# RWKV-7 chunk solve: the next chunk's token transposes in two pieces, set between the products of the triangular inverse

### What does this kernel compute?

```python
def rwkv7_scan(r, w, kk, kka, k, v, s0):
    def step(S, inp):
        r_t, w_t, kk_t, kka_t, k_t, v_t = inp
        sa = jnp.einsum('bzhvk,bzhk->bzhv', S, -kk_t)
        S = S * w_t[..., None, :] + sa[..., None] * kka_t[..., None, :] + v_t[..., None] * k_t[..., None, :]
        return S, jnp.einsum('bzhvk,bzhk->bzhv', S, r_t)
    ...
    s_fin, ys = lax.scan(step, s0, xs)
```

### Which lines change?

Three things are changed in the order of the work; no instruction is added or taken away. TensorE's transposes were one part behind level 5, ahead of Z. They become part 2 (alpha and kappa, 8 transposes, between Z and G) and part 3 (beta and the values, with the small rk products, between G and H). VectorE's preparation is cut behind alpha: the turning of dx into XT now comes before rho, beta and rk, and the copies of the transposed values move behind the addition of H. ScalarE's copies of the transposed values move from ahead of the Z copies to behind the copies of G.

```diff
@@ rwkv_tensor, prep
-                else:
-
-                    s = c % 2
+                elif part == 2:
+
                     until(pe, l, "alpha", c + 1)
-                    until(pe, l, "beta", c + 1)
                     until(pe, l, "kappa", c + 1)
-                    until(pe, l, "rk", c + 1)
                     until(pe, l, "decays", c + 1)
                     until(pe, l, "p_inv", c + 1)
                     for d in range(2):
                         for ft in range(2):
-                            q = 2 * d + ft
-                            at = slice(q * P, (q + 1) * P)
-                            pe.transpose(PS[:, 0, at], E[s][:, d, ft, 0, :], ident[:])
+                            at = slice((2 * d + ft) * P, (2 * d + ft + 1) * P)
+                            pe.transpose(PS[:, 0, at], E[c % 2][:, d, ft, 0, :], ident[:])
+                            pe.transpose(PS[:, 2, at], kd[:, d, ft, :], ident[:])
+                else:
+
+                    until(pe, l, "beta", c + 1)
+                    until(pe, l, "rk", c + 1)
+                    for d in range(2):
+                        for ft in range(2):
+                            at = slice((2 * d + ft) * P, (2 * d + ft + 1) * P)
                             pe.transpose(PS[:, 1, at], ab[:, d, ft, :], ident[:])
-                            pe.transpose(PS[:, 2, at], kd[:, d, ft, :], ident[:])
@@ rwkv_tensor, solve
-                    if c + 1 < NT and lv in (3, 5):
-                        prep(c + 1, (3, 5).index(lv) + 1)
+                    if c + 1 < NT and lv == 3:
+                        prep(c + 1, 1)
...
                     group(5 + 2 * d, P, lambda h: XT[d][:, h, :], lambda h: R[s][d][:, h, :])\
                         .then_inc(S[f"dx_mm{d}"].sem, 1)
-                if c == NL:
+                if c + 1 < NT:
+                    prep(c + 1, 2)
+                else:
                     beside(4)
...
                             mm.then_inc(S[f"t1_mm{d}"].sem, 1)
-                if c == NL:
+                if c + 1 < NT:
+                    prep(c + 1, 3)
+                else:
                     beside(5)
@@ rwkv_scalar, solve
                 diagonal(c)
-                if c + 1 < NT:
-                    prep(c + 1, 2)
...
                     a_.activation(Zs[d][b, :, :].rearrange("p h t -> p (h t)"), PS[b, 4 + 2 * d, :], ACT.Copy)\
                         .then_inc(S[f"t1{d}"].sem, 1)
-                if c == NL:
+                if c + 1 < NT:
+                    prep(c + 1, 2)
+                else:
                     beside(5)
                     beside(6)
@@ rwkv_vector, prep
                     v_.tensor_tensor(E[s][:, :, :, 0, :], E[s][:, :, :, 0, :], bc(kk[:, :, cols]), ALU.mult)\
                         .then_inc(S["alpha"].sem, 1)
+                elif part == 3:
                     v_.tensor_tensor(E[s][:, :, :, 1, :], E[s][:, :, :, 1, :], bc(rwz[:, RW_R:RW_R + 2, cols]), ALU.mult)\
                         .then_inc(S["rho"].sem, 1)
...
-                else:
+                elif part == 4:
                     mm_("tok_T", c + 1)
@@ rwkv_vector, solve
                     v_.tensor_tensor(half_, half_, PS[b, 5 + 2 * d, :], ALU.add).then_inc(S[f"gh{d}"].sem, 1)
-                if c == NL:
+                if c + 1 < NT:
+                    prep(c + 1, 4)
+                else:
                     beside(6)
```

More of the change, by code:

```diff
@@ L1546, in solve @@
                     mm.then_inc(S[f"yl_mm{d}"].sem, 1)
-            for part in range(3):
+            for part in range(4):
                 prep(0, part)
@@ L1914, in rwkv_vector @@
             v_.reduce_sum(stack32, ident[:].rearrange("p (j c) -> p c j", c=QUAD), AX).then_inc(S["packed"].sem, 1)
-            for part in range(1, 4):
+            for part in range(1, 5):
                 prep(0, part)
```

### Where does the old version spend its time?

The page is one execution under the profiler, slowest core; times in us unless marked ns, Lnnn a source line. Parts: engine busy times, 40 slices in busy tenths (PEclk is TensorE's granted clock), DMA queues, the critical chain, the costliest instruction groups (busy, mean ns, idle before and its releaser), DMA issues. The chain is left out here.

```text
span 3347.7 us, 60900 instructions
## 1 busy us (share of the span) xinstructions
PE 3085.1 (92%) x25864; PEld 2803.0 (84%) x25864; DVE 1890.4 (56%) x2719; ACT 1054.4 (31%) x1588; POOL 343.0 (10%) x403
## 2 busy tenths in 40 slices
PE   6999999999777799999999999999995778999998
PEld 6999878887566679998789998799784666999986
DVE  5677565555655666775657775634665556422235
ACT  2111254234422252112531113523443214411134
POOL 2000111002211130001100001100131002100010
PEclk8999999999887799999999999999996888999999
DMA  5344343300000133443444434521100003222135
GB/s 210 126 150 150 120 139 120 129 26 26 27 3 13 50 124 126 150 150 126 139 138 151 150 138 130 152 83 66 37 3 28 3 13 102 83 75 75 63 118 165
DMA packets 62933, 324.38 MB, mean 97 GB/s; under 512 B 8784, under 2 KB 12688, under 8 KB 43408
## 3 DMA queue, kind: packets, MB, share of 16 engines
q1 hardware_dynamic: 62736, 321.52, 28.3%
HBM read 318.18 MB, written 3.31 MB: 96 GB/s over the span
## 5 line engine op out<-in xcount | busy, mean ns | idle before, releaser
L2174 PE MATMUL PS<-h_hi,wi_hi 128*128 128x384 f32 (+1 forms) x3360 | 800.1, 310 | 22.0 <-issue 13.7
L2174 PE MATMUL PS<-h_lo,wi_hi 128*128 128x384 f32 (+1 forms) x3360 | 797.8, 309 | 0.0
L2174 PE MATMUL PS<-h_hi,wi_lo 128*128 128x384 f32 (+1 forms) x3360 | 797.6, 309 | 0.0
L2174 PEld LDWEIGHTS PS<-h_hi,wi_hi 128*128 128x128 f32 x3360 | 526.7, 188 | 25.5 <-issue 16.2
L2174 PEld LDWEIGHTS PS<-h_lo,wi_hi 128*128 128x128 f32 x3360 | 526.9, 188 | 0.6
L2174 PEld LDWEIGHTS PS<-h_hi,wi_lo 128*128 128x128 f32 x3360 | 526.6, 188 | 0.6
L2257 PE MATMUL PS<-wo_hi,a_hi 128*128 128x512 f32 x968 | 392.9, 406 | 21.1 <-DVE wo_lo L2561 13.5
L2561 DVE TENSOR_TENSOR wo_lo<-wo,wo_hi 128x1024 fp32r<-128x1024 f32 x208 | 256.1, 1231 | 262.2 <-ACT wo_hi L2362 261.0
L2257 PE MATMUL PS<-wo_hi,a_lo 128*128 128x512 f32 x968 | 378.6, 391 | 0.0
L2257 PE MATMUL PS<-wo_lo,a_hi 128*128 128x512 f32 x968 | 378.2, 391 | 0.0
L2015 DVE SCALAR_TENSOR_TENSOR macc<-wm,csil,macc 128x512 f32<-128x512 f32 x476 | 366.3, 770 | 16.9
(11 more groups left out here) (316 smaller groups left out, 3955.2 us busy)
## 6 DMA issues: line engine op xcount, KB each, us to landing
wi<-in_wi SPq DMA_DIRECT2D x88, 1024.0 KB, 5.0
wo<-in_wo SPq DMA_DIRECT2D x176, 512.0 KB, 3.6
wm<-in_wm SPq DMA_DIRECT2D x36, 2048.0 KB, 8.0
wi<-in_win SPq DMA_DIRECT2D x24, 1024.0 KB, 5.2
wo<-in_wout SPq DMA_DIRECT2D x32, 512.0 KB, 3.6
x<-in_x SPq DMA_DIRECT2D x1, 2048.0 KB, 26.8
wq<-in_wq SPq DMA_DIRECT2D x2, 1024.0 KB, 4.9
out_y_sample<-x SPq DMA_DIRECT2D x4, 512.0 KB, 5.5
```

The costliest lines, as they stand in the source:

```text
L2174: mm = pe.matmul(PSF[0:cols, at:at + GW[g]], st, h[g][:, k, :], start=(k == 0 and q == 0), stop=(k == KD - 1 and q == 2))
```

### How fast was the old version?

| | before |
|---|---|
| time, median of 3 runs | 3363.7 us (3356.47 to 3367.32) |
| the profiled execution: time, span | 3349.48 us, 3347.7 us |
| mean granted TensorE clock, of full speed | 0.952 |
| TensorE (PE) busy | 3085.1 us, 92% |
| VectorE (DVE) busy | 1890.4 us, 56% |
| ScalarE (ACT) busy | 1054.4 us, 31% |
| GpSimd (POOL) busy | 343.0 us, 10% |

### Did it help?

Faster: a run takes 1.2% less time than it did.

| | before | after |
|---|---|---|
| time, median | 3360.09 us (4 runs, 3354.0 to 3367.32) | 3317.91 us (4 runs, 3312.02 to 3329.34) |
| the profiled execution: time, span | 3349.48 us, 3347.7 us | 3312.02 us, 3310.2 us |
| mean granted TensorE clock | 0.952 | 0.954 |
| PE / DVE / ACT / POOL busy, us | 3085.1 / 1890.4 / 1054.4 / 343.0 | 3082.8 / 1889.6 / 1053.7 / 341.9 |

The ratio after to before is 0.9878, 95% interval 0.9839 to 0.9917: 42 us less by the medians, 37.5 us less between the two profiled spans. Busy times hardly move, so the gain is waiting taken out, not work. The next fence is the page of the changed kernel.

What follows compares the result with a forecast made beforehand. No engine is full; a serial chain through TensorE, VectorE and ScalarE sets the pace. Eight passages at 3.8 us give 30 us, the prologues 3 us: 3363.7 - 33, near 3331; predicted 3332 us, range 3317 to 3350.

Steps and rivals of the forecast that it cites:

- Z needs XT alone: Chunk solves, after the dx product: Z waits only for XT, no longer for rk; H starts near 1003.1 instead of 1006.90.
- The total: Whole kernel: 30 us from eight passages and 3 us from the prologues, 33 us less than 3363.7.
- A passage was to save 3.8 us: From dx to H in each of eight passages: H starts near 1003.1 instead of 1006.90, 30 us in all.
- The price of a transpose: Between Z and G: eight transposes take 1.7 us at the spacing of before and hide ScalarE's copy of Z.
- A lower clock in the other four passages: TensorE's clock in the passages: no loss in the 3.8 us saved; a lower clock appears only in the slower case.
- The prologue: In each layer's prologue: eight transposes go into the wait for rk, saving 1.0 to 1.7 us, together 3 us.
- The step that sets Z's place: After dx: diagonal copies end at 997.36, Z's second-direction half starts at about 997.6 and ends at 998.7.
- new, scattered gaps: Slower case, in each passage: moved copies delay the next chunk and TensorE's clock drops; 2 us net lost, about 3380 us; slower 0.03.
- the second piece ends about when these copies do: Between G and H: transposes of about 1.6 us end at 1003.1, about when ScalarE's copies of G are out.
- The copies moved behind H: Behind H: they delay VectorE's output work by some 1.5 us, hidden by 4 us of output products on TensorE.

### Why the prediction came true, and which of its terms was mis-sized

**What the gain is.** The main cause: the product with the inverse (Z) stood behind work for the next chunk that it didn't need, on two engines at once. From the start of the last level's product (dx) to Z took 7.19 us before and 1.90 us after, in the mean of eight passages; Z to the next product, G, then took 0.8 us more (3.89 against 3.08), and the step from G to the one behind it, H, was unchanged (2.44 and 2.47 us). Net 4.46 us for a passage and 35.6 us for eight, of 37.5 us between the profiled spans and 42 us between the medians. The 0.8 us isn't the price of the eight transposes now between Z and G: in the four passages at a granted clock of 1.00 Z to G took 3.07 us with them, as long as before without them, and in the other four, where Z and some of the transposes ran at half the clock, 4.69 us.

**Both engines' orders were needed.** With VectorE's order put back alone (rho, beta and rk again ahead of the turning into XT) the kernel took 3346.99 us, and kept a third of the gain. With VectorE's cut alone, TensorE's and ScalarE's orders as before, it took 3375.4 us, 14 us more than before, since TensorE then waited 4.2 us instead of 2.5 us for rk, in the mean of eight passages. One without the other gives 1.1 us for a passage, or takes 2.2 us; together they give 4.5 us. ScalarE's move was not tried by itself. By the code TensorE's order can't do without it: the copies wait for transposes that now stand behind G, and G waits for ScalarE's copy of Z. In the trace of before it was no brake: the second copy of Z waited 0.25 us for TensorE and not for the copies ahead of it. The prediction had this right: after the change Z needs XT alone, and XT is bounded by ScalarE's diagonal copies and VectorE's turning. The Trainium skill, "PSUM — Partial Sum Buffer", Engine vs sequencer instructions, says that the queues of ScalarE, VectorE and GpSimd are strictly first in, first out, and that TensorE's matmuls start in program order. The trace with VectorE's cut alone agrees: XT was complete at 1005.98 us, and Z, which needed it, started at 1012.19, behind the transposes.

**The total.** 33 us was predicted and 42 us measured (28 to 54 us by the interval of the ratio). The measured 3317.91 us lies inside the range of 3317 to 3350 us by 0.9 us, and so close to an edge that is luck. A passage was to save 3.8 us and saved 4.46. Of the 0.66 us between them, 0.27 us lies in the passage that was taken as the measure: there H started 12.44 us behind dx, in the mean of eight 12.71. The other 0.39 us is what is left of two errors that partly cancel, the first two of these steps:

- *The price of a transpose.* The prediction priced eight transposes at 1.7 us "at the spacing of before". That spacing, 0.21 us, was the price at half the clock: all 40 alpha transposes of before took 421 ns or more, behind waits of TensorE of 1.7 to 3.1 us, and of 6.0 us in the prologues. In the changed kernel 40 such transposes took 273 ns in the median, and at the full clock they start 0.11 us apart, so that eight take 0.9 us. This is the term that was mis-sized. In the four passages at a granted clock of 1.00, G started 4.9 to 5.0 us behind dx, where the prediction had 5.9, and H 7.4 us, where it had 8.6.
- *A lower clock in the other four passages.* The sum put this at nothing. Z's matmuls ran in part at half the clock and ended 5.1 to 5.7 us behind dx, where the prediction had 4.2, and H started at 8.6 to 9.4 us.
- *The prologue.* 1.0 to 1.7 us was predicted for each. From the first decay product to chunk 0's first product it took 13.5 and 13.3 us in the two layers before, and 11.4 and 11.3 us after. Not all of this reached the solves: in the first layer chunk 0's first product came 0.6 us earlier (927.99 and 927.41), since the decay products began 1.5 us later.

The step that sets Z's place held. The prediction had the second direction's half of Z start 3.1 us behind dx, bounded by ScalarE's last diagonal copy, and end at 4.2 us. In the four passages at the full clock it started at 2.95 to 3.06 us and ended at 4.1 to 4.2 us.

**What the clock gave.** Without any change of order, 22 useless transposes in TensorE's wait made the kernel 7 us faster by the medians (3354.11 against 3361.21 us), and the passage 1.5 us shorter, since the transposes behind them ran in 273 instead of 421 ns at a granted clock of 1.00. In the changed kernel the four passages at a clock of 0.72 to 0.85 took 10.94 us, 3.6 us less than the mean of before, at a clock that was no higher than before (0.77 to 0.88): this the order gave by itself. The four at 1.00 took 9.25 us, 5.3 us less. So about 0.8 to 1.5 of the 4.46 us could be the clock's and 3 to 3.6 us the order's. This split is an estimate: the filled kernel keeps the transposes ahead of Z, and the changed one doesn't. The prediction had the clock only as a danger ("new, scattered gaps bring a lower granted clock to TensorE"). It went the other way in half of the passages, where the granted clock rose to 1.00, and stayed at 0.72 to 0.85 in the other half; what decides between the two, the runs don't show. The Trainium skill, "TensorE: Matmul & The Clock Gate", What's actually happening, has the clock set by how busy TensorE has been recently, at 1.2 or 2.4 GHz; the two spacings of the same transpose, 0.21 and 0.11 us, agree.

**Two pieces or one.** With all the transposes between Z and G the kernel took 3333.15 us, 15 us more than with two pieces. The second piece lengthened that step by 1.4 us, while between G and H it hid behind ScalarE's 1.21 us of copies. The prediction's step, that the second piece ends about when these copies do, held: H waited 0.28 us for ScalarE where it had waited 1.33 us.

**The copies moved behind H** did not reach the path. The output products started 1.84 us behind H before and after, and VectorE's three copies (1.5 us) ran under TensorE's output products.

### What carries over to other kernels?

Where the queues are in order, ask of each instruction on a serial chain which instructions stand ahead of it that it doesn't need, on every engine of the chain: clearing one engine alone can make it slower, since the wait that remains is fed by the work that was moved back. Independent work goes where another engine's copy must be waited for anyway, in pieces no longer than that copy. And before a row's duration is used as a price, look at the granted clock of its stretch: these transposes, priced behind a wait, started 0.21 us apart, and 0.11 us apart in a fuller stretch.

### What did the runs show of the hardware that I had not expected?

- A 128x128 fp32 transpose cost 0.11 us at the full clock (273 ns for one, overlapped) and 0.21 us at half (421 ns). In the kernel before, all alpha transposes in both layers ran at half the clock, behind waits of 1.7 to 3.1 us (6.0 us in the prologues), although the mean granted clock over one such chunk's period was 0.92.
- Work that computes nothing made the kernel faster: 22 transposes in each of eight waits, 7 us in all by the medians (interval of the ratio 0.9961 to 0.9989).
- Part of what was saved was lost again elsewhere, in the one trace of each kernel. The eight stretches from a chunk's first product to its dx summed to 194.8 us before, 199.7 us with the wait filled and 198.4 us with the change. The runs don't show whether it is the same cause each time.
